# Pair 0's expert weights requested slot by slot, two sum slots released one product earlier, one low part moved ahead, fewer filler matmuls, and masked products written in a row

## The chip, the cores and the metric

The program runs on one core of one Trainium2 chip. The metric is the device time of one execution in microseconds (us), given as the median over several runs. The core has five engines with a queue of instructions each, and they meet only at semaphores: PE (TensorE, the matmuls; PEld are its weight loads), DVE (VectorE), ACT (ScalarE), POOL (GpSimd) and SP (SyncE, which here only issues DMA transfers).

## The reference, cut to what matters

A decoder trunk of two layers works on 512 tokens of width 1024 in float32. Each layer adds three things to the residual stream: a token mixer (layer 0 a Conformer convolution, layer 1 gated linear attention, GLA), a cross attention to 256 memory tokens, and a hierarchical mixture of experts (MoE).

```
att = sum_k q[i,k] * k[j,k] * decay           # GLA, in chunks of 64 tokens, 4 heads
o   = att @ v + (q * exp(b)) @ state          # masked product + product with the state of the chunk before
state = exp(b_last) * state + k_dec^T @ v

g_sel = argmax(h @ w_grp + b_grp)             # MoE: 4 groups of 8 experts, one group per token
two best experts of that group, softmax gates
y = (silu(x @ w_gate[e]) * (x @ w_up[e])) @ w_down[e]     # 1024 -> 512 -> 1024, 32 experts
x = x + sum of gate * y over the two experts
```

## The kernel before

**The ring.** All large weights pass through `ring`, six slots of 2 MB. SP walks through the tiles in a fixed order and, before it requests a tile, waits for the semaphore of the matmul group that was the last to use the slot (`release`). Before the MoE of a layer the six slots hold, in the order in which pair 0 of the experts takes them over: `xq` 0 and `xq` 1 (they give way to the two `gate` matrices), `xo` 0 and the sum tile `mix_w` (to the two `up` matrices), the sum tile `mix_x` and `xo` 1 (to the two `down` matrices).

**Sum tiles and products.** The square projections around the MoE are computed from seven products of quarter matrices, `product(u, s, ...)` with s from 1 to 7 (they are shown under L716 in the profile). Four sums of the weight quarters lie in `mix_w`, four sums of the input quarters in `mix_x`. In `xo(l)` the last user of both tiles is the projection `mixed_xo[l][1]`, whose products are written in the order 6, 7, 4, 5, 3; product 3 reads a weight quarter and the input itself. `pair_loads` requests the weights of one pair of experts; for pair 0 it waits for both slots of a kind and then requests four half matrices.

**Entry of the MoE.** The router ends in `xo`; its second half of tokens runs on DVE as `second[0]` (first expert), `second[1]` (second expert) and `second[2]` (places). `high` (ACT) and `low` (DVE) split the transposed activations into a high and a low float32r part (`hhi`, `hlo`), in eight turns. On PE, `moe(l)` calls `moe_segment(l, 0, True)`, which is `opening(0)`: 16 matmuls with `hhi`, then 16 with `hlo` (L1031), the latter after `low(l, 5)`. Then come four filler matmuls `keep_busy(4, 2)` (L646), the count of the second half of tokens `counted(l, 1)` (L905, L910), which needs `hot_ready` of both experts, the count of all tokens (L1179), `opening(1)`, and the first gate product (`up`, L952), which needs pair 0's `gate` weights. The `up` weights are needed 32 matmul rows later, the `down` weights (L980) after that.

**Steady MoE.** There are 16 pairs. A slot is requested again as soon as PE has read it (`gate_full`, `up_full`, `y_full`), so the transfers follow PE.

**GLA outputs.** `outputs(h)` runs once for each of the four heads. For each of four blocks of 128 tokens it writes one masked product (L1254, `masked`, 128 output rows) and two products with the state (L1260, 64 output rows each, alternating between the lower and the upper half of the output rows; the first chunk has none). ACT (`roots`, L2043) and DVE (`gated`, L2758 and L2763) take the results out, and PE's `turned(h)` (L1271) transposes what they wrote. DVE's `states(h, ...)` (L2744, L2747) makes the states that `outputs(h)` waits for, and stands behind `gated(2)` in DVE's queue for the second part of head 3.

A matmul of the program in float32 shows as two PE rows in the trace, so "x16" of L716 is eight matmuls.

Of the kernel before, what the change touches and what calls it, by code (L numbers as in the profile page):

```python
# [26 lines left out]
P = 128  # L27
# [155 lines left out]
def build(nc, a, out):  # L183
# [3 lines left out]
    n = 0  # L187
# [15 lines left out]
    with ExitStack() as ctx:  # L203
# [378 lines left out]
        def _(pe):  # L582
# [167 lines left out]
            def attention(l):  # L750
                def scores(n):
                    h = HEAD_ORDER[n]
                    for j in ((2, 3), (5, 4))[h % 2]:
                        pe.wait_ge(*read(("mix", mixed_xq[l][h // 2].no, j)))
                    for sp in range(2):
                        b = take(("s", l, n, sp))
                        for st in range(2):
                            t = 2 * sp + st
                            mm = group(bank(b, st * NMEM, (st + 1) * NMEM),
                                       lambda j: qT[:, 2 * h + j, t * P:(t + 1) * P],  # L760
                                       lambda j: kT[:, 2 * h + j, :], 2)
                        mm.then_inc(bank_full[b], 1)

                def turn(n):
                    pe.wait_ge(p_ready, 8 * l + 2 * n + 2)
                    for mc in range(2):
                        transposes(("pt", l, n, mc),
                                   [probs[:, (2 * n + t // 2) % 4, t % 2, mc * P:(mc + 1) * P] for t in range(TT)])

                def values(n):  # L770
                    h = HEAD_ORDER[n]
                    for mc in range(2):
                        pe.wait_ge(*read(("pt", l, n, mc)))
                    for c in (2 * h, 2 * h + 1):
                        b = take(("o", l, c))
                        group(bank(b), lambda mc: vM[:, mc, c * P:(c + 1) * P],
                              lambda mc: pT[n % 2][mc], 2).then_inc(bank_full[b], 1)

                ni = 2 + 3 * l
                u0, u1 = mixed_xq[l]  # L780
                product(u0, 1, hT, lambda k: wait_h(pe, ni, k))
                product(u0, 2, hT, lambda k: wait_h(pe, ni, 4 + k))
                product(u0, 6, hT)
                product(u0, 7, hT)
                norm_sums(ni, 7)
                for j in (5, 4, 3):
                    product(u0, j, hT)
                plan.width = 5
                plan.next = 2
                product(u1, 1, hT)  # L790
                if l == 0:
                    for j in range(4):
                        pe.wait_ge(*read(("k", l, j)))
                        pe.wait_ge(*read(("v", l, j // 2, j % 2)))
                else:
                    pe.wait_ge(s_back, 16)
                scores(0)
                product(u1, 2, hT)
                scores(1)
                product(u1, 6, hT)  # L800
                product(u1, 7, hT)
                turn(0)
                product(u1, 5, hT)
                turn(1)
                values(0)
                product(u1, 4, hT)
                values(1)
                product(u1, 3, hT)
                scores(2)
                scores(3)  # L810
                for kind in MIXED:
                    release[tile_no[(l, kind, 3 - l)]] = ("mix", mixed_xo[l][1].no, 3)

                def ready(k):
                    pe.wait_ge(*read(("o", l, k)))

                product(mixed_xo[l][0], 1, oT, ready)
                turn(2)
                product(mixed_xo[l][1], 1, oT, None, (0,))
                turn(3)  # L820
                values(2)
                values(3)
                product(mixed_xo[l][1], 1, oT, None, (1,))
                for i in range(2):
                    product(mixed_xo[l][i], 2, oT, lambda k: ready(4 + k))
# [344 lines left out]
            def moe(l):  # L1170
                for b in (4, 5, 6, 7):
                    pe.wait_ge(bank_read[b], plan.uses[b])
                moe_segment(l, 0, True)
                keep_busy(4, 2)
                counted(l, 1)
                b = take(("ct", l), 2)
                for t in range(TT):
                    for j in range(2):
                        mm = pe.matmul(bank(b, 0, NE), onesR[:, :], hotR[j][:, t, :], start=(t == 0 and j == 0),  # L1179
                                       stop=(t == TT - 1 and j == 1))  # L1180
                mm.then_inc(bank_full[b], 1)
                worst = moe_segment(l, 0)
                branches.append(nc.cur_bb)
                pe.br_cond(worst > SL, f"pe_more{l}", f"pe_on{l}")
                nc.switch_bb(f"pe_on{l}")
# [61 lines left out]
            def outputs(h):  # L1247
                pe.wait_ge(*read(("att", h)))
                pe.wait_ge(state_done, (NCH - 1) * (h + 1))
                for j in range(2):  # L1250
                    take(("go_ps", h, j), 6 + j)
                for t in range(TT):
                    b, col = 6 + t // 2, 256 * (t % 2)
                    mm = pe.matmul(bank(b, col, col + 256), masked[h % 2][:, t, :], vG[:, t, h * 256:(h + 1) * 256],  # L1254
                                   start=True, stop=False, skip_group_check=True)
                    for c in (2 * t, 2 * t + 1):
                        if c == 0:
                            continue
                        lo = CH * (c % 2)
                        mm = pe.matmul(PS[lo:lo + CH, b * BANK + col:b * BANK + col + 256],  # L1260
                                       R5[:, h * T + c * CH:h * T + (c + 1) * CH], state[:, (c - 1) * 256:c * 256],
                                       start=False, stop=True, skip_group_check=True)
                    if t % 2:
                        mm.then_inc(bank_full[b], 1)
# [89 lines left out]
        def _(sp):  # L1354
# [19 lines left out]
            def pair_loads(l, p, first_wait, r):  # L1374
                g = seg[l]
                main = first_wait is not None
                for kind, key in enumerate(("gate_full", "up_full", "y_full")):
                    if first_wait is not None and not p:
                        for e in range(2):
                            sp.wait_ge(*first_wait[2 * kind + e])  # L1380
                    if first_wait is not None and whole(p):
                        if kind < 2:
                            sp.wait_ge(g[key], 2 * p)
                        else:
                            sp.wait_ge(g[key], p)
                        for e in range(2):
                            slot = pair_slot(l, 2 * kind + e)
                            w = a[("moe_w_gate", "moe_w_up", "moe_w_down")[kind]][l, 2 * p + e]
                            sp.dma_start(ring[:, slot, :], w.rearrange("(p k) n -> p (k n)", p=P)).then_inc(ring_ld[slot][0], 16)
                        continue  # L1390
                    for h in range(2):
                        if p or first_wait is None:
                            if kind < 2:
                                sp.wait_ge(g[key], 2 * NP * r + (2 * p - 1 + h))
                            elif h == 0:
                                sp.wait_ge(g[key], YS * r + p)
                        for e in range(2):
                            slot = pair_slot(l, 2 * kind + e)
                            w = a[("moe_w_gate", "moe_w_up", "moe_w_down")[kind]][l, 2 * p + e]
                            nk = C if kind < 2 else FC  # L1400
                            w = w.rearrange("(p k) n -> p k n", p=P)[:, h * nk // 2:(h + 1) * nk // 2, :]
                            done = ring_ld[slot][h] if main else ov_ld[l][kind]
                            sp.dma_start(dst_half(slot, h).rearrange("p (k n) -> p k n", k=nk // 2),
                                         w).then_inc(done, 16)
# [696 lines left out]
        def _(dve):  # L2101
# [332 lines left out]
            def xo(l):  # L2434
# [32 lines left out]
                make_onehot(seg[l], 0, slice(0, 2), 1)  # L2467
                low(l, 3)
                low(l, 4)
                second[0]()  # L2470
                low(l, 5)
                second[1]()
                second[2]()

# [397 lines left out]
```

## Time and profile before

| what | value |
|---|---|
| median of 3 runs | 1782.4 us (1780.67 to 1782.74) |
| time of the profiled execution | 1781.85 us |
| span of the profiled execution | 1780.1 us |
| PE busy | 1753.8 us, 99% of the span |
| PEld, DVE, ACT, POOL busy | 63%, 43%, 22%, 22% |
| HBM read | 472.05 MB, mean 268 GB/s over the span, about 427 GB/s inside both MoE stages |

The span is what the trace covers; the 1.75 us between it and the time of the same execution lie around it. Busy time of PE counts a matmul from its start to a modelled end, so 99% says that PE hardly ever stands still, not that each of its rows is as short as it could be. Layer 0's MoE begins near 437 us, the GLA outputs run from 1034 to 1102 us, and layer 1's MoE begins near 1298 us.

### The profile page before, as it was taken

The page shows a single profiled execution, that of the slowest core. Times are in us where ns is not written, and L with a number is a line of the kernel's source. Part 1 is how long each engine was busy: PE and PEld are TensorE (multiplying, and loading weights), DVE is VectorE, ACT ScalarE, POOL GpSimd, SP SyncE. Part 2 cuts the span into 40 slices and gives each one's busy share as a digit, 9 for nine tenths or more (in the row PEclk, how much of TensorE's full clock was granted, in tenths as well). Part 3 has the DMA queues.
Part 4 walks back from the last instruction along what each step waited for, and adds up shares of the span by engine and source line. Part 5 has one row for each costly group of instructions (what it writes and reads, how often), then busy time and mean ns, then how long its engine had stood idle before and what let it go on. Part 6 is the DMA issues. An engine that isn't in the chain of part 4 may idle for free. (4 is left out here: it accounts for less than half of the span.)

```text
span 1780.1 us, 21520 instructions
## 1 busy us (share of the span) xinstructions
PE 1753.8 (99%) x8704; PEld 1119.3 (63%) x8704; DVE 772.4 (43%) x1405; ACT 387.2 (22%) x705; POOL 392.3 (22%) x243
## 2 busy tenths in 40 slices
PE   9999999999999999999999999999999999999997
PEld 7486888887545454545478877887755454545443
DVE  4999853555223232323247524445523232323234
ACT  2343511222111111111135233121211111111112
POOL 2678874330000000000064322523100000000001
PEclk9999999999999999999999999999999999999998
DMA  9124451105999999999961212202299999999994
GB/s 311 47 95 142 143 189 48 77 22 212 396 425 427 427 427 426 428 428 422 420 239 50 95 48 95 95 1 99 85 391 429 422 427 427 426 428 428 427 420 190
DMA packets 71927, 477.74 MB, mean 268 GB/s; under 512 B 5454, under 2 KB 9980, under 8 KB 40716
## 3 DMA queue, kind: packets, MB, share of 16 engines
q1 hardware_dynamic: 70044, 470.09, 64.6%
q0 software_dynamic: 736, 3.15, 0.6%
q10 hardware_dynamic: 1040, 3.03, 0.4%
q8 instruction: 73, 1.20, 0.3%
q14 instruction: 34, 0.28, 0.0%
HBM read 472.05 MB, written 4.19 MB: 268 GB/s over the span
## 5 line engine op out<-in xcount | busy, mean ns | idle before, releaser
L716 PE MATMUL PS<-ring 128*128 128x256 f32 (+1 forms) x1472 | 313.6, 372 | 2.9 <-DVE hT L2163 2.3
L716 PEld LDWEIGHTS PS<-ring 128*128 128x128 f32 x1472 | 270.1, 192 | 41.6 <-issue 8.0
L952 PE MATMUL PS<-ring,hT 128*64 128x512 f32 x1024 | 223.5, 593 | 1.0 <-DMA ring<-in_moe_w_up 1.0
L952 PE MATMUL PS<-ring,xg 128*64 128x512 f32 x1024 | 223.0, 592 | 0.3 <-DMA ring<-in_moe_w_up 0.3
L980 PE MATMUL PS<-ring,hT 128*64 128x512 f32 x960 | 212.6, 595 | 0.0
L2375 DVE TENSOR_TENSOR xT<-PS,xT 128x512 f32<-128x512 f32 x256 | 158.4, 682 | 52.2 <-PE PS L994 52.2
L2403 DVE SCALAR_TENSOR_TENSOR hT<-hT,small,PS 128x512 f32<-128x512 f32 x32 | 23.9, 748 | 361.8 <-PE PS L952 361.8
L1584 POOL TENSOR_TENSOR ring<-ring 128x1024 f32<-128x1024 f32 x18 | 43.4, 2410 | 565.8 <-DMA ring<-in_gla_w_in 482.2
L952 PEld LDWEIGHTS PS<-ring,xg 128*64 128x64 f32 x1024 | 74.5, 137 | 146.1 <-issue 146.1
L952 PEld LDWEIGHTS PS<-ring,hT 128*64 128x64 f32 x1024 | 74.3, 137 | 144.7 <-issue 144.3
L980 PEld LDWEIGHTS PS<-ring,hT 128*64 128x64 f32 x960 | 66.3, 137 | 122.1 <-issue 119.9
L2389 DVE TENSOR_TENSOR ylo<-PS,yhi 128x1024 fp32r<-128x1024 f32 (+1 forms) x32 | 38.1, 1192 | 209.3 <-ACT yhi L1834 202.9
L2558 DVE SCALAR_TENSOR_TENSOR PS<-RU,R,PS 128x512 f32<-128x512 f32 x168 | 111.9, 749 | 0.0
L994 PE MATMUL PS<-onehotT,yhi 128*128 128x512 f32 x256 | 105.4, 412 | 1.2 <-DVE xT L2375 1.2
L1647 POOL TENSOR_TENSOR dg<-hT 128x512 f32<-128x512 f32 x1 | 1.3, 1277 | 477.3 <-ACT hT L2080 477.3
L994 PE MATMUL PS<-onehotT,ylo 128*128 128x512 f32 x256 | 101.2, 395 | 0.0
L716 PE MATMUL PS<-hT,ring 128*128 128x256 f32 x384 | 85.6, 379 | 0.0
L716 PEld LDWEIGHTS PS<-hT,ring 128*128 128x128 f32 x384 | 72.8, 190 | 11.1 <-issue 1.4
L1825 ACT ACTIVATE hT<-PS 128x512 f32<-128x512 f32 x32 | 19.2, 599 | 265.0 <-PE PS L1001 265.0
L1593 POOL TENSOR_TENSOR ring<-ring 128x1024 f32<-128x1024 f32 x18 | 46.8, 2597 | 132.4 <-PE PS L716 132.2
L2163 DVE TENSOR_TENSOR xT<-PS,xT 128x512 f32<-128x512 f32 x56 | 38.6, 689 | 85.4 <-PE PS L716 85.2
L1009 PE MATMUL PS<-onehot,hhi 128*128 128x256 f32 x448 | 73.6, 286 | 0.0
(338 smaller groups left out, 2284.4 us busy)
## 6 DMA issues: line engine op xcount, KB each, us to landing
ring<-in_moe_w_gate SPq DMA_DIRECT2D x48, 2048.0 KB, 15.2
ring<-in_moe_w_up SPq DMA_DIRECT2D x48, 2048.0 KB, 18.5
ring<-in_moe_w_down SPq DMA_DIRECT2D x48, 2048.0 KB, 12.7
ring<-in_moe_w_gate SPq DMA_DIRECT2D x32, 1024.0 KB, 13.8
ring<-in_moe_w_up SPq DMA_DIRECT2D x32, 1024.0 KB, 16.0
ring<-in_moe_w_down SPq DMA_DIRECT2D x32, 1024.0 KB, 13.7
ring<-in_xa_w_kv SPq DMA_DIRECT2D x16, 1024.0 KB, 7.3
ring<-in_gla_w_in SPq DMA_DIRECT2D x12, 1024.0 KB, 10.1
```

The lines of the kernel that those rows point to most:

```text
L716: mm = pe.matmul(bank(b, wide * a, wide * a + wide), lhs, rhs, start=(s in (1, 2, 7) and a == 0 and k == 0), stop=(a == parts[-1] and k == 3),
L952: mm = pe.matmul(PS[e * SL:(e + 1) * SL, kind * BANK:(kind + 1) * BANK], x[:, k, (2 * (p % 2) + e) * SL:(2 * (p % 2) + e + 1) * SL], ring[ ...
L980: mm = pe.matmul(PS[e * SL:(e + 1) * SL, (2 + half) * BANK:(3 + half) * BANK], hidT[:, k, e * SL:(e + 1) * SL], ring[:, pair_slot(l, 4 + e ...
L994: mm = pe.matmul(bank(b), w[:, c * P:(c + 1) * P], onehotT[(p - 1) % 2][:, :], start=(w is yhi), stop=(w is ylo))
L1009: mm = pe.matmul(bank(b, (c - c0) * 256, (c - c0 + 1) * 256), h[:, t, c * P:(c + 1) * P], onehot[:, q % 2, t, :], start=(h is hhi and t == 0),
L1584: pool.tensor_tensor(w_sum(u, 1), quarter(u, 1, 1), quarter(u, 1, 0), ALU.add).then_inc(w_mixed, 1)
L1593: pool.tensor_tensor(quarter(u, 0, 1), quarter(u, 0, 1), w_sum(u, 2), ALU.subtract).then_inc(w_last, 1)
L2163: dve.tensor_tensor(d, product_bank(u, s), d, ALU.add).then_inc(bank_read[plan.at[key][0]], 1)
L2375: dve.tensor_tensor(xT[:, c, :], bank(UNIT_BANK[b]), xT[:, c, :], ALU.add).then_inc(g[f"x_read{b}"], 1)
L2389: dve.tensor_tensor(ylo[:, cols], PS[:, 2 * BANK + cols.start:2 * BANK + cols.stop], yhi[:, cols].bitcast(F32), ALU.subtract).then_inc(g[" ...
L2403: dve.scalar_tensor_tensor(hidden, sil, gcol, bank(1), ALU.mult, ALU.mult).then_inc(g["hidden_ready"], 1)
L2558: ins = dve.scalar_tensor_tensor(acc, src, w, acc, ALU.mult, ALU.add)
```

## The change

Four edits. The weights of pair 0 are requested expert by expert: each wait is followed by the two halves of that one matrix. The two sum tiles count as free after product 5 of `mixed_xo[l][1]`, no longer after product 3. `low(l, 5)` stands ahead of `second[0]`, and one filler matmul is left of four. In `outputs(h)` the four masked products stand in a row ahead of the seven products with the state; because two blocks share a PSUM bank, only the first of each bank now carries the start flag.

```diff
-                    release[tile_no[(l, kind, 3 - l)]] = ("mix", mixed_xo[l][1].no, 3)
+                    release[tile_no[(l, kind, 3 - l)]] = ("mix", mixed_xo[l][1].no, 5)
...
-                keep_busy(4, 2)
+                keep_busy(1, 2)
...
                 for t in range(TT):
                     b, col = 6 + t // 2, 256 * (t % 2)
-                    mm = pe.matmul(bank(b, col, col + 256), masked[h % 2][:, t, :], vG[:, t, h * 256:(h + 1) * 256],
-                                   start=True, stop=False, skip_group_check=True)
+                    pe.matmul(bank(b, col, col + 256), masked[h % 2][:, t, :], vG[:, t, h * 256:(h + 1) * 256],
+                              start=(t % 2 == 0), stop=False, skip_group_check=True)
+                for t in range(TT):
+                    b, col = 6 + t // 2, 256 * (t % 2)
                     for c in (2 * t, 2 * t + 1):
...
-                    if first_wait is not None and not p:
+                    if main and not p:
                         for e in range(2):
                             sp.wait_ge(*first_wait[2 * kind + e])
+                            slot = pair_slot(l, 2 * kind + e)
+                            w = a[("moe_w_gate", "moe_w_up", "moe_w_down")[kind]][l, e]
+                            nk = C if kind < 2 else FC
+                            w = w.rearrange("(p k) n -> p k n", p=P)
+                            for h in range(2):
+                                sp.dma_start(dst_half(slot, h).rearrange("p (k n) -> p k n", k=nk // 2),
+                                             w[:, h * nk // 2:(h + 1) * nk // 2, :]).then_inc(ring_ld[slot][h], 16)
+                        continue
...
                 low(l, 4)
+                low(l, 5)
                 second[0]()
-                low(l, 5)
                 second[1]()
```

PE, the outputs of GLA head 0 (`AT` holds the masked attention, `memT` the states, `R` the decayed queries, `RC` the values):

```order
 L716 MATMUL PS<-ring 128x256 x16
-L1254 MATMUL PS<-RC,AT 128x256
-L1260 MATMUL PS<-memT,R 64x256
-L1254 MATMUL PS<-RC,AT 128x256
-L1260 MATMUL PS<-memT,R 64x256 x2
-L1254 MATMUL PS<-RC,AT 128x256
-L1260 MATMUL PS<-memT,R 64x256 x2
-L1254 MATMUL PS<-RC,AT 128x256
-L1260 MATMUL PS<-memT,R 64x256 x2
+L1254 MATMUL PS<-RC,AT 128x256 x4
+L1262 MATMUL PS<-memT,R 64x256 x7
 L716 MATMUL PS<-ring,hT 128x256 x8
```

The same eleven matmuls remain; the output shape now changes from 128 to 64 rows once in a head, where it changed back and forth four times.

DVE before the change, from the low parts 3 and 4 of layer 0 through the first to the second expert of the second half of tokens (`hlo` is the low part, `hotR` the chosen expert):

```order
L2306 TENSOR_TENSOR onehot<-iota,ptab 128x256 x2
L2232 TENSOR_TENSOR hlo<-PS,hhi 128x32x16
L2232 TENSOR_TENSOR hlo<-PS,hhi 128x16x32
L2263 RECIPROCAL small<-small 128x2
...
L2286 TENSOR_TENSOR rt<-rt 128x2
L2232 TENSOR_TENSOR hlo<-PS,hhi 128x16x32
L2256 TENSOR_TENSOR rt<-rt 128x64
```

The same place in the changed kernel:

```order
L2316 TENSOR_TENSOR onehot<-iota,ptab 128x256 x2
L2242 TENSOR_TENSOR hlo<-PS,hhi 128x32x16
L2242 TENSOR_TENSOR hlo<-PS,hhi 128x16x32 x2
L2273 RECIPROCAL small<-small 128x2
...
L2296 TENSOR_TENSOR rt<-rt 128x2
L2266 TENSOR_TENSOR rt<-rt 128x64
```

The low part 5 moved from behind the chain of the first expert (16 operations, from the reciprocal on) to its front.

SP before the change, the requests for pair 0 in layer 0 with the semaphores that each waits for (`bank_full` is raised by the last product that used a slot):

```order
L1403 DMA ring<-in_moe_w_gate 128x2048 [waits bank_full5,bank_full0]
L1403 DMA ring<-in_moe_w_gate 128x2048 x3
L1403 DMA ring<-in_moe_w_up 128x2048 [waits bank_full5,bank_full7]
L1403 DMA ring<-in_moe_w_up 128x2048 x3
L1403 DMA ring<-in_moe_w_down 128x2048 [waits bank_full5]
L1403 DMA ring<-in_moe_w_down 128x2048 x3
```

The same requests in the changed kernel:

```order
L1388 DMA ring<-in_moe_w_gate 128x2048 [waits bank_full0]
L1388 DMA ring<-in_moe_w_gate 128x2048
L1388 DMA ring<-in_moe_w_gate 128x2048 [waits bank_full5]
L1388 DMA ring<-in_moe_w_gate 128x2048
L1388 DMA ring<-in_moe_w_up 128x2048 [waits bank_full7]
L1388 DMA ring<-in_moe_w_up 128x2048
L1388 DMA ring<-in_moe_w_up 128x2048 [waits bank_full5]
L1388 DMA ring<-in_moe_w_up 128x2048
L1388 DMA ring<-in_moe_w_down 128x2048 [waits bank_full5]
L1388 DMA ring<-in_moe_w_down 128x2048
L1388 DMA ring<-in_moe_w_down 128x2048 [waits bank_full5]
L1388 DMA ring<-in_moe_w_down 128x2048
```

Each matrix now has a wait of its own; the number of transfers and their sizes stay.

## Rows read from the trace of the kernel before

**Rows 1.** Waits of PE: waiting line, releaser, us in total, times, longest.

```profile
PE PS L1031 <- DVE hlo L2232: 3.6, 2, 1.9
PE PS L952 <- DMA ring<-in_moe_w_up: 1.3, 4, 0.6
```

**Rows 2.** Timeline of PE, entry of layer 0's MoE: start, us, operation, rows, idle before.

```profile
423.04 2.08 PE L1031 MATMUL PS<-onehot,hhi 128*128 128x256 f32 x16
426.97 3.34 PE L1031 MATMUL PS<-onehot,hlo 128*128 128x256 f32 x16 [1.85 <-DVE hlo L2232]
430.11 1.45 PE L646 MATMUL PS<-ones,ident 128*128 128x128 f32 x8
431.32 0.28 PE L905 MATMUL PS<-hotR,triR 128*128 128x64 f32 x1
...
437.36 5.37 PE L952 MATMUL PS<-ring,hT 128*64 128x512 f32 x24
```

**Rows 3.** Timeline of PE, entry of layer 1's MoE.

```profile
1284.98 2.13 PE L1031 MATMUL PS<-onehot,hhi 128*128 128x256 f32 x16
1288.91 2.17 PE L1031 MATMUL PS<-onehot,hlo 128*128 128x256 f32 x16 [1.79 <-DVE hlo L2232]
1290.92 1.05 PE L646 MATMUL PS<-ones,ident 128*128 128x128 f32 x8
1291.73 0.28 PE L905 MATMUL PS<-hotR,triR 128*128 128x64 f32 x1
```

**Rows 4.** Windows, `hlo` rows of both entries: busy times, granted clock, DMA share, GB/s.

```profile
427.00:430.10 3.10, 3.10 (x16) 3.10 (x17) 0.94 (x5) 0.00 (x0) 0.00 (x0) 0.59 1.01 420
1288.90:1290.90 2.00, 1.99 (x16) 1.99 (x17) 0.98 (x5) 0.00 (x0) 0.00 (x0) 1.00 1.02 387
```

**Rows 5.** Timeline of DVE, the router's second half in layer 0.

```profile
420.05 1.28 DVE L2232 TENSOR_TENSOR hlo<-PS,hhi 128x512 fp32r<-128x512 f32 x2
422.15 0.17 DVE L2263 RECIPROCAL small<-small 128x2 f32<-128x2 f32 x1 [0.82 <-ACT small L1703]
...
426.23 0.68 DVE L2232 TENSOR_TENSOR hlo<-PS,hhi 128x512 fp32r<-128x512 f32 x1
...
427.60 0.23 DVE L2259 SCALAR_TENSOR_TENSOR hotR<-rt,iota 128x64 fp32r<-128x64 f32 x1
```

**Rows 6.** Timeline of ACT, the high parts 4 and 5 of layer 0.

```profile
419.50 1.08 ACT L1764 ACTIVATE hhi<-PS 128x512 fp32r<-128x512 f32 x2 [0.19 <-PE PS L727]
```

**Rows 7.** Timeline of PE, outputs of GLA head 2 and what stands around.

```profile
1077.00 3.62 PE L716 MATMUL PS<-ring,hT 128*128 128x256 f32 x16
1080.45 0.59 PE L1254 MATMUL PS<-RC,AT 128*128 128x256 f32 x2
1080.98 0.65 PE L1260 MATMUL PS<-memT,R 128*64 128x256 f32 x2
1081.55 0.70 PE L1254 MATMUL PS<-RC,AT 128*128 128x256 f32 x2
1082.18 0.65 PE L1260 MATMUL PS<-memT,R 128*64 128x256 f32 x4
1082.76 0.70 PE L1254 MATMUL PS<-RC,AT 128*128 128x256 f32 x2
...
1085.19 1.14 PE L1242 MATMUL PS<-RC,EB 64*128 64x256 f32 x8
```

**Rows 8.** Timeline of PE, router logits of layer 1: eight rows of 64 outputs.

```profile
1262.58 1.08 PE L846 MATMUL PS<-hT,wr 128*64 128x256 f32 x8
```

**Rows 9.** Timeline of DVE, the last states of GLA head 3.

```profile
1091.07 1.51 DVE L2747 SCALAR_TENSOR_TENSOR memT<-memT,small,PS 128x256 f32<-128x256 f32 x3 [0.52 <-PE PS L1242]
```

**Rows 10.** Timeline of SP, first `up` requests of layer 0's pair 0.

```profile
417.90 1.97 SPq L1403 DMA_DIRECT2D ring<-in_moe_w_up  x4
```

**Rows 11.** Windows of PE alone, just after layer 0's MoE begins: PE busy, clock, DMA share, GB/s.

```profile
438.00:441.00 3.00, 3.00 (x18) 1.00 0.47 197
```

**Rows 12.** Weight loads of the products with the state: count, ns min/median/max, first and last start.

```profile
L1260 PEld LDWEIGHTS PS<-memT,R x56: 132/134/136, 1034.6 to 1097.0; 128*64 128x64 f32 x56
```

## The prediction

> **What bounds the kernel now.** I read the busy times first: PE is busy in 99% of the span, so time is won only by taking work or waiting off PE. I then read PE's waits, to see where it still stands. The longest group that this change can reach is the `hlo` half of `opening(0)`, which waits for a low part on DVE, once in each layer; the other of interest is the wait for `up` weights in the MoE, four times in all [rows 1]. Next I read the timelines of PE around both MoE entries [rows 2, 3] with the granted clock [rows 4], and that of the GLA outputs [rows 7]. In the GLA outputs PE waits for nothing, but the reader should look at start-to-start times there: two rows of a masked product stream in about 0.43 us elsewhere, and here each such piece takes 0.53 to 0.63 us. Last I read DVE, ACT and SP where PE would meet them if it came earlier [rows 5, 6, 9, 10].
>
> **Part 1, the low part and the fillers.** In layer 0 the `hhi` rows end at 423.04 + 2.08 = 425.12 and the first count row starts at 431.32: 6.20 us [rows 2]. Inside lie a wait of 1.85 us, sixteen `hlo` rows and eight filler rows. The wait is for low part 5, which DVE runs from 426.23 to 426.91, behind the chain of the first expert [rows 5]. Its input, high part 5, was done on ACT at 419.50 + 1.08 = 420.58 [rows 6]. DVE ends low parts 3 and 4 at 421.33 and then idles 0.82 us until the reciprocal at 422.15 [rows 5]. A low part takes 0.68 us alone, and 0.64 us in a pair, so it fits into that idle time: the chain of the first expert is not late, and low part 5 is done near 422.0, three us ahead of PE. The wait goes, in both layers.
>
> What PE does then: sixteen `hlo` rows at full clock take 1290.92 − 1288.91 = 2.01 us, and eight filler rows 1291.73 − 1290.92 = 0.81 us, so the two that are left take 0.20 us [rows 3]. From the end of the `hhi` rows to the first count row that is 2.2 us. Layer 0: 6.20 − 2.2 = 4.0 us. Layer 1: 1284.98 + 2.13 = 1287.11 to 1291.73 is 4.62 us, less 2.2 gives 2.4 us [rows 3]. Layer 0 gains more because, behind the same kind of wait, its `hlo` rows ran at a granted clock of 0.59, in layer 1 at 1.00 [rows 4]; without the wait I expect full clock in both. **Part 1 is 6.4 us.**
>
> Is the cover of the fillers needed? They stood ahead of the count, which needs the second expert. In layer 0 that is ready at 427.60 + 0.23 = 427.83, and 0.6 us earlier when low part 5 no longer stands in the chain: 427.2 [rows 5]. PE comes to the count at 425.12 + 2.2 = 427.3. So nothing is late next; if it were, the price is at most the 0.6 us of filler that went. Behind the count DVE's places, one-hot tables and low parts 7 and 6 follow PE's count at the same distance as before.
>
> **Part 2, the masked products in a row.** The block of head 2 runs from 1080.45 to 1085.19, 4.74 us [rows 7]; the other three heads repeat it to 0.01 us. A piece of one masked product takes 0.53 us the first time and 0.63 us (1081.55 to 1082.18) when it follows products of 64 output rows; a piece of two products with the state takes 0.58 us (1082.18 to 1082.76) [rows 7]. In a stream without changes of shape, sixteen rows of 128x256 take 1080.45 − 1077.00 = 3.45 us, 0.216 us a row, 0.43 us a product [rows 7]. So four masked products in a row: 0.53 + 3 × 0.43 = 1.83 us. For the seven products with the state I take the nearest rows, other products of 64 output rows: eight rows last 1.08 us [rows 8] where four last 0.65 us [rows 7], so four more rows cost 0.43 us. Fourteen rows: 0.58 + 10 × 0.108 = 1.65 us. Together 3.48 us, a gain of 1.26 us in a head. Bounds: if the 64-row products gain nothing from standing in a row, 14 × 0.58 / 4 = 2.03 us and the gain is 0.88; if the changes of shape are not what costs, it is 0. I take 1.26, because [rows 7] has both kinds of piece longer than its stream.
>
> This gain is kept where PE has nothing else to wait for: heads 0, 1 and 3. For head 2 something is late next. DVE makes the last states of head 3 after an idle of 0.52 us [rows 9]; before that it is held by `gated(2)`, which follows ACT's chain of gates and roots, and that chain starts ahead of head 2's outputs and does not move with them. So these states, done at 1091.07 + 1.51 = 1092.58, can come only 0.52 us earlier [rows 9], and PE stands close behind them. Of head 2's 1.26 us I keep 0.6, the 0.52 and a little slack; the rest becomes a new wait at head 3's first masked product. **Part 2 is 3 × 1.26 + 0.6 = 4.4 us**, bounds 0 and 3.2 below, 5.0 above (no new wait).
>
> **Part 3, the loads.** Before, the `up` and `down` weights of layer 0's pair 0 leave SP together from 417.90 on [rows 10]. In 438 to 441 us the DMA share falls to 0.47: all four matrices are in by about 439.4, and the DMA engines have nothing left to do until PE frees a slot [rows 11]. PE starts the gate products at 437.36 and reaches the `up` weights after 32 rows, 32 / 24 of 5.3 us or 7.1 us later, at 444.4 [rows 2]. With part 1 it comes 4.0 us earlier, at 440.4. So the weights were never late, and are not late even without this edit; requesting them earlier makes them lie longer. Behind SP's waits stand only the same pair's other requests and pair 1's, which wait for PE in any case. Product 5 instead of 3 moves two requests by a few us, into DMA time that was idle. I cost part 3 at nothing; its cover is the 5 us by which `up` was early, about 1 us of which is left without the edit.
>
> **Sum.** 1781.85 − 6.4 − 4.4 = 1771.05, say **1771.1 us**, against the profiled execution's own time (span 1780.1 and 1.75 around it). The median of the runs shown is 0.55 us higher; the forecast for a median is then up to 1771.6.
>
> **Rivals.** *A, the DMA stream is the bound in the MoE, and the entry's gain is handed back.* For it: PE waits for `up` weights four times [rows 1]. Against it: the waits are 1.3 us in two stages together, and the stream did not run through from pair 0, it stood half idle in 438 to 441 us and went on when PE freed slots [rows 11]. If it held, only part 2 is left: 1781.85 − 4.4 = 1777.5. Chance 0.06.
>
> *B, the clock falls all the same.* Three fillers fewer leave PE with less to do at the entry. In layer 0 the clock was down for `hlo` and fillers, 3.14 + 1.21 us where layer 1 took 2.01 + 0.81 [rows 2, 3]: 1.5 us. If it falls in both layers, 3.0 us of the gain are lost: 1774.1. For it: layer 0 shows it after a mere 1.85 us of standing still. Against it: it fell behind a wait which is now gone. Chance 0.10. The Trainium skill, "TensorE: Matmul & The Clock Gate", Part 1, says that the throttled state is the default and that activity releases it, which speaks against taking fillers away; by that rule the result would be this rival's, and the trace agrees only in so far as the fall followed a wait.
>
> *C, the changes of shape cost nothing by themselves*, and the longer pieces are pipeline ends that remain: part 2 gives 0, 1781.85 − 6.4 = 1775.4. For it: a piece's excess of 0.10 us is there even at the first masked product, which follows rows of its own shape. Chance 0.10.
>
> *D, slower: seven products in a row expose their weight loads.* Each load of 64 columns takes 0.13 us [rows 12], and without masked products between them each row could cost load plus stream, 0.13 + 0.216 = 0.35 us: 14 × 0.35 = 4.9 us, a head 1.83 + 4.9 = 6.7, 2.0 us slower, four heads 7.9 us: 1781.85 − 6.4 + 7.9 = 1783.4. It turns the sign once a head costs more than 4.74 + 6.4 / 4 = 6.34 us. Against it: eight rows of that shape last 1.08 us, 0.13 each, with their loads [rows 8]. Chance 0.04. The Trainium skill, "TensorE: Matmul & The Clock Gate", Part 3, says that a weight load overlaps running matmuls only where the row group differs; these products differ in the column group alone, so by that rule D would hold, and [rows 8] disagree.
>
> *E, the change does little*, because a stall that I don't see takes the place of both: about 1780. Chance 0.04.
>
> **How the numbers follow.** The forecast has 0.66: both parts, with its own range 1769.5 to 1772.7 (part 2 between 3.2 and 5.0, part 1 within half a us, the median's 0.55). The range for 8 in 10 reaches to B and C and leaves out A, D and E above (0.14) and little below: **1769 to 1776**. A measurement of this kernel can tell 0.2%, 3.6 us, from no change. The forecast, B and C are faster by more, 0.86; A stands at 4.4 us and goes mostly there too (0.03); the rest of A and E are the same, 0.07; D is slower only by a little and stands for anything worse, 0.04.
>
> **What would show it.** The `hlo` rows should follow the `hhi` rows without a wait in both layers, at clock 1.00, and the first count row should come 2.2 us after them. A GLA head should take about 3.5 us from its first masked to its last state product, with two kinds of rows and one seam. Ahead of head 3 a new wait of 0.5 to 0.7 us for DVE's states should stand. `up` and `down` of pair 0 should land 10 us and more ahead of their first row, and pairs 1 to 15 take as long as before. The prediction is wrong if the `hlo` rows still wait (low part 5 late on ACT), if a head stays above 4.4 us, or if the waits for `up` weights late in the MoE grow by about 4 us.

## The result, and the profile after

The changed kernel takes 1770.6 us in the median of 6 runs (1770.21 to 1772.41), the kernel before 1781.84 us beside it: ratio 0.9939, 95% interval 0.9926 to 0.9952. The forecast was 1771.1 us. The profiled span falls from 1780.1 to 1770.1 us.

PE's waits, with the same columns as [rows 1]: the wait for the low part is gone from the list, the waits for `up` weights are still there, and a new one stands at the masked products (L1254), for which the profile names no engine.

```profile
PE PS L646 <- POOL iota L1478: 2.8, 1, 2.8
...
PE PS L952 <- DMA ring<-in_moe_w_up: 2.0, 3, 0.9
...
PE PS L1254 <- issue: 0.4, 1, 0.4
```

The entry of layer 0's MoE on PE, beside [rows 2]:

```profile
423.75 2.08 PE L1031 MATMUL PS<-onehot,hhi 128*128 128x256 f32 x16
425.66 2.08 PE L1031 MATMUL PS<-onehot,hlo 128*128 128x256 f32 x16
427.58 0.38 PE L646 MATMUL PS<-ones,ident 128*128 128x128 f32 x2
427.72 0.28 PE L905 MATMUL PS<-hotR,triR 128*128 128x64 f32 x1
427.83 0.49 PE L910 MATMUL PS<-hotR,onesR 128*128 128x64 f32 x3
428.16 0.28 PE L905 MATMUL PS<-hotR,triR 128*128 128x64 f32 x1
...
433.77 5.37 PE L952 MATMUL PS<-ring,hT 128*64 128x512 f32 x24
```

From the first `hhi` row to the first gate product it was 437.36 − 423.04 = 14.32 us [rows 2] and is 433.77 − 423.75 = 10.02 us: 4.30 us less. The `hlo` rows take the short form that only layer 1 had before, at full clock. The windows of both entries (busy times, granted clock, DMA share, GB/s, as in [rows 4]):

```profile
425.60:427.60 2.00, 2.00 (x19) 2.00 (x19) 1.76 (x9) 0.80 (x3) 0.00 (x0) 1.00 1.00 414
1280.10:1282.10 2.00, 2.00 (x19) 2.00 (x19) 1.76 (x9) 0.76 (x3) 0.00 (x0) 1.00 1.02 416
```

In layer 1 the first `hhi` row starts at 1278.20 and the first count row at 1282.23, 4.03 us where it was 1291.73 − 1284.98 = 6.75 us [rows 3]: 2.7 us less. On DVE low part 5 now fills the idle time ahead of the reciprocal, which shrinks from 0.82 us [rows 5] to 0.22:

```profile
420.75 1.88 DVE L2242 TENSOR_TENSOR hlo<-PS,hhi 128x512 fp32r<-128x512 f32 x3
422.85 0.17 DVE L2273 RECIPROCAL small<-small 128x2 f32<-128x2 f32 x1 [0.22 <-ACT small L1713]
...
427.69 0.22 DVE L2269 SCALAR_TENSOR_TENSOR hotR<-rt,iota 128x64 fp32r<-128x64 f32 x1
```

The outputs of GLA heads 2 and 3 on PE, beside [rows 7]. Eleven matmuls now make two groups of rows; head 3 starts after an idle of 0.43 us:

```profile
1075.01 1.89 PE L1254 MATMUL PS<-RC,AT 128*128 128x256 f32 x8
1076.83 1.94 PE L1262 MATMUL PS<-memT,R 128*64 128x256 f32 x14
1078.70 1.13 PE L1242 MATMUL PS<-RC,EB 64*128 64x256 f32 x8
...
1086.90 1.97 PE L1254 MATMUL PS<-RC,SS 128*128 128x256 f32 x8 [0.43 <-issue]
1088.79 1.94 PE L1262 MATMUL PS<-memT,R 128*64 128x256 f32 x14
1090.66 1.09 PE L1273 MATMUL PS<-ident,RK 128*128 128x128 f32 x8
...
1094.14 1.09 PE L1273 MATMUL PS<-ident,RK 128*128 128x128 f32 x8 [0.66 <-DVEq L2779]
```

Head 2 takes 1078.70 − 1075.01 = 3.69 us where it took 4.74 [rows 7]. The idle of 0.43 us counts from the modelled end of the row before it. From start to start, the eight rows of L716 ahead of head 3 took 1092.79 − 1090.96 = 1.83 us before and take 1086.90 − 1084.48 = 2.42 us now, so the new wait costs PE 0.59 us. DVE's last states of head 3 end at 1085.28 + 1.51 = 1086.79, and PE starts 0.11 us behind them; the idle of 0.52 us that DVE had ahead of them [rows 9] is down to 0.24:

```profile
1083.38 1.66 DVE L2773 SCALAR_TENSOR_TENSOR RK<-PS,small,RK 128x256 f32<-128x256 f32 x4
1085.28 1.51 DVE L2757 SCALAR_TENSOR_TENSOR memT<-memT,small,PS 128x256 f32<-128x256 f32 x3 [0.24 <-issue]
```

The requests of pair 0 in layer 0 on SP: the `up` group now begins at 393.66, where it began at 417.90 [rows 10].

```profile
393.66 20.87 SPq L1388 DMA_DIRECT2D ring<-in_moe_w_up  x4
414.57 4.79 SPq L1388 DMA_DIRECT2D ring<-in_moe_w_down  x4
437.46 4.99 SPq L1413 DMA_DIRECT2D ring<-in_moe_w_gate  x4
```

The DMA engines are empty before PE frees the first slot: share 0.00 in a stretch where pair 0 was still loading before.

```profile
434.00:437.00 3.00, 3.00 (x16) 1.01 (x14) 0.70 (x7) 0.50 (x2) 0.00 (x0) 1.00 0.00 0
```

### The profile page after: what moved, and what is told of

It reads as the page before. It is cut to its first block and busy times, and to the rows that moved or that the text cites. A ratio compares the mean times of both kernels' runs of the same rounds, so it can differ in the third digit from the quotient of the medians.

```text
span 1770.1 us, 21490 instructions
## 1 busy us (share of the span) xinstructions
PE 1747.1 (99%) x8692; PEld 1118.8 (63%) x8692; DVE 772.0 (44%) x1405; ACT 387.2 (22%) x705; POOL 392.4 (22%) x243
## 5 line engine op out<-in xcount | busy, mean ns | idle before, releaser
L716 PE MATMUL PS<-ring 128*128 128x256 f32 (+1 forms) x1472 | 313.7, 372 | 2.9 <-DVE hT L2173 2.3
L716 PEld LDWEIGHTS PS<-ring 128*128 128x128 f32 x1472 | 270.2, 192 | 41.7 <-issue 8.0
L716 PE MATMUL PS<-hT,ring 128*128 128x256 f32 x384 | 85.6, 379 | 0.0
L716 PEld LDWEIGHTS PS<-hT,ring 128*128 128x128 f32 x384 | 72.8, 190 | 11.1 <-issue 1.4
```

The lines of the kernel that those rows point to most:

```text
L716: mm = pe.matmul(bank(b, wide * a, wide * a + wide), lhs, rhs, start=(s in (1, 2, 7) and a == 0 and k == 0), stop=(a == parts[-1] and k == 3),
```

## The experiments

Ten kernels. A ratio is to the kernel before, on the same chip. The three versions under "What the GLA rows cost" ran once each and are read from their traces alone.

### Each part alone

The loads alone: the first and the fourth hunk of the diff above.

```diff
-                    release[tile_no[(l, kind, 3 - l)]] = ("mix", mixed_xo[l][1].no, 3)
+                    release[tile_no[(l, kind, 3 - l)]] = ("mix", mixed_xo[l][1].no, 5)
...
-                    if first_wait is not None and not p:
+                    if main and not p:
...
```

> The kernel before with the loads alone (pair 0 requested slot by slot, sum slots free after product 5). My theory: pair 0's weights were never late, so the time is that of before, ratio 1.000 within 0.001, and in the trace only the up and down requests start earlier. The rival, that the earlier transfers carry part of the gain because the MoE is bound by its DMA stream: 2 us or more faster, ratio 0.999 or less, with fewer PE waits for up weights late in the MoE.

Measured: 1.0003 (0.9994 to 1.0012). The `up` requests go out at 392.97, as in the changed kernel, and the DMA engines are already empty from about 430 us on, but PE enters the MoE at the same distance as before. The loads alone are worth nothing, and no rival in which they carry the gain survives.

The entry alone: low part 5 and the fillers.

```diff
-                keep_busy(4, 2)
+                keep_busy(1, 2)
...
+                low(l, 5)
                 second[0]()
-                low(l, 5)
```

> The kernel before with low part 5 moved and one filler instead of four, nothing else. My theory: the wait ahead of the hlo rows goes in both layers and the first count row comes 1.9 us after the hhi rows; 4.3 us gained in layer 0 and 2.7 in layer 1, together 7.0 us, ratio 0.9961. The rival that the gain is handed back to the DMA stream: the entry is shorter, but PE waits for up weights grow by as much, ratio near 1.000.

Measured: 0.9964 (0.9950 to 0.9977), 6.4 us of 1781.8, a little less than the two entries gain in the profile: they are 433.52 − 423.39 = 10.13 us and 1291.38 − 1281.30 = 10.08 us long, 4.2 and 2.8 us shorter than before. No wait for pair 0's weights appears, although they were requested as late as before: the cover held without part 3, too. PE's waits for `up` weights were 2.6 us in this profile, all of them past 800 us in layer 0 or past 1320 us in layer 1:

```profile
PE PS L952 <- DMA ring<-in_moe_w_up: 2.6, 4, 1.5
```

These waits follow the edits a little. In the four profiles in which PE still waits for low part 5 (the kernel before and the versions with the loads, the fillers or the masked products alone) they are 1.3, 1.1, 1.5 and 1.0 us; in the eight without that wait they are 1.4 to 2.6 us, 2.0 in the mean. So a small part of what rival A describes does happen: of the 7 us by which PE comes earlier, about 0.8 us returns as waits for `up` weights. With one profile for each version the size is only an estimate.

The masked products in a row alone, the third hunk.

```diff
-                    mm = pe.matmul(bank(b, col, col + 256), masked[h % 2][:, t, :], vG[:, t, h * 256:(h + 1) * 256],
-                                   start=True, stop=False, skip_group_check=True)
+                    pe.matmul(bank(b, col, col + 256), masked[h % 2][:, t, :], vG[:, t, h * 256:(h + 1) * 256],
+                              start=(t % 2 == 0), stop=False, skip_group_check=True)
+                for t in range(TT):
+                    b, col = 6 + t // 2, 256 * (t % 2)
```

> The kernel before with the masked products in a row, nothing else. My theory: each GLA head falls from 4.74 to 3.7 us, 0.4 us come back as a wait ahead of head 3, together 3.4 us gained, ratio 0.9981. If the changes of shape cost nothing of their own and the gain in the changed kernel came from elsewhere, the heads stay at 4.7 us and the ratio is 1.000.

Measured: 0.9983 (0.9974 to 0.9992), 3.0 us; the heads take 3.69 us and head 3 waits 0.42 us. The three parts multiply to 1.0003 × 0.9964 × 0.9983 = 0.9950, inside the interval of the whole change.

### The entry, taken apart

```diff
+                low(l, 5)
                 second[0]()
-                low(l, 5)
```

> The kernel before with low part 5 moved and all four fillers kept. My theory, that the wait is the larger part: the hlo rows follow the hhi rows at once in both layers, the first count row comes 0.6 us later than with one filler, 5.8 us gained where both edits gain 6.4 to 7.0, ratio 0.9967. The rival that the fillers are the larger part: 2 us or less.

Measured: 0.9967 (0.9956 to 0.9979). Its entry on PE has no wait, and all fillers at full clock:

```profile
423.56 2.13 PE L1031 MATMUL PS<-onehot,hhi 128*128 128x256 f32 x16
425.53 2.08 PE L1031 MATMUL PS<-onehot,hlo 128*128 128x256 f32 x16
427.45 1.05 PE L646 MATMUL PS<-ones,ident 128*128 128x128 f32 x8
428.26 0.28 PE L905 MATMUL PS<-hotR,triR 128*128 128x64 f32 x1
```

```diff
-                keep_busy(4, 2)
+                keep_busy(1, 2)
```

> The kernel before with one filler instead of four, low part 5 not moved. My theory: the wait of 1.8 us stays in both layers, 0.6 us of filler go in each (0.9 where the clock has fallen), ratio 0.9993, within noise. The rival that fillers hold the clock up: the rows behind the wait run below full clock in both layers and the entry is not shorter.

Measured: 1.0000 (0.9988 to 1.0011). In the trace the way from the first `hhi` row to the first gate product is 437.18 − 423.44 = 13.74 us in layer 0 and 12.14 in layer 1, 0.6 and 0.7 us less than before, too little for the timing to tell. The wait stays, and in layer 0 so does the fallen clock:

```profile
427.37 3.20 PE L1031 MATMUL PS<-onehot,hlo 128*128 128x256 f32 x16 [1.79 <-DVE hlo L2232]
430.37 0.63 PE L646 MATMUL PS<-ones,ident 128*128 128x128 f32 x2
```

So the moved low part carries the entry, and the fillers give what they last, 0.6 to 0.7 us a layer in the traces.

**The clock.** Four profiles have the wait in layer 0: the kernel before and the versions with the loads alone, the fillers alone and the masked products alone. In three of them the granted clock fell behind it: its mean over the `hlo` rows is 0.59 [rows 4], 0.60 and 0.62, because they begin at 2.4 GHz (1.00) and go on at 1.2 GHz (0.50). The two levels in the kernel before (busy times, granted clock, DMA share, GB/s):

```profile
426.90:427.50 0.60, 0.53 (x4) 0.53 (x5) 0.53 (x4) 0.00 (x0) 0.00 (x0) 1.00 1.06 423
427.60:430.00 2.40, 2.40 (x13) 2.40 (x13) 0.45 (x2) 0.00 (x0) 0.00 (x0) 0.50 0.99 416
```

The fourth, with the masked products alone, waited as long and kept full clock:

```profile
426.07 2.18 PE L1031 MATMUL PS<-onehot,hlo 128*128 128x256 f32 x16 [1.85 <-DVE hlo L2234]
428.09 1.05 PE L646 MATMUL PS<-ones,ident 128*128 128x128 f32 x8
```

Layer 1 never fell in these four. About 1.5 us of layer 0's 4.3 are therefore a gain over the profiled execution, not over every one. Where the wait is gone, no profile of this study shows the clock down in the entry. The same difference between executions shows near 185 us, where PE waits 2.2 to 2.3 us for DVE in all twelve profiles: behind that wait the granted clock is 0.50 in seven of them, the kernel before and the changed one included, and 1.00 in five, among them the version with the masked products alone. First the kernel before, then that version:

```profile
186.00:188.00 2.00, 2.00 (x11) 2.00 (x11) 2.00 (x4) 0.13 (x1) 1.86 (x2) 0.50 0.03 8
186.00:188.00 2.00, 2.00 (x21) 2.00 (x20) 2.00 (x5) 0.65 (x3) 1.86 (x2) 1.00 0.04 8
```

The Trainium skill, "TensorE: Matmul & The Clock Gate", Part 1, says that the point at which the clock changes varies between runs of one kernel. These profiles differ by more than that, namely in whether it falls at all behind the same wait.

### What the GLA rows cost

Two masked products, then the products with the state of that bank, twice in a head:

```diff
-                for t in range(TT):
+                for two in range(2):
+                    for t in (2 * two, 2 * two + 1):
...
+                    for t in (2 * two, 2 * two + 1):
```

> The changed kernel with the outputs of a head written bank by bank: two masked products, the three or four products with the state of that bank, and the same for the second bank. The streams are equal in all versions, 8 rows of 0.216 us for the masked products and four pairs of 0.43 us for the state, 3.46 us. If each change of output shape costs the same, 1.28 us over eight changes in the kernel before and 0.23 us over two in the changed one, four changes cost 0.46 to 0.64 us and a head takes 3.9 to 4.1 us. If only a run of four masked products or none gains, it is 3.7 or 4.7 us.

Measured, head 1 on PE:

```profile
1054.61 1.03 PE L1255 MATMUL PS<-RC,SS 128*128 128x256 f32 x4
1055.56 1.08 PE L1263 MATMUL PS<-memT,R 128*64 128x256 f32 x6
1056.57 1.13 PE L1255 MATMUL PS<-RC,SS 128*128 128x256 f32 x4
1057.63 1.08 PE L1263 MATMUL PS<-memT,R 128*64 128x256 f32 x8
1058.64 1.13 PE L1242 MATMUL PS<-RC,EB 64*128 64x256 f32 x8
```

1058.64 − 1054.61 = 4.03 us. Eight, four and two changes of shape give 4.74, 4.03 and 3.69 us over the same streams of 3.46 us: 0.16, 0.14 and 0.12 us a change in the mean, and each change saved brings 0.18 us from eight to four and 0.17 us from four to two. The cost follows the number of changes. The start flags are not its cause, since this version has the same as the changed kernel. Nor is it a wait of the products with the state for the masked product to which they add: one, two and four masked products in a row take 0.53 us [rows 7], 1055.56 − 1054.61 = 0.95 us and 1.82 us until the first product with the state starts, each time 0.1 us more than their stream of 0.43, 0.86 and 1.73 us, however far back that masked product lies. The products with the state take as long with three of them in a group (1.01 us) as with four: the upper half of the output rows holds two of them in both. The Trainium skill, "TensorEngine Tiling (Array Packing)", Key Properties, says that a change of the tiling mode drains the engine. The runs agree in that each change costs time, 0.12 to 0.18 us; the drain itself is not seen in a trace.

The products with the state in two column halves:

```diff
-                        mm = pe.matmul(PS[lo:lo + CH, b * BANK + col:b * BANK + col + 256],
-                                       R5[:, h * T + c * CH:h * T + (c + 1) * CH], state[:, (c - 1) * 256:c * 256],
-                                       start=False, stop=True, skip_group_check=True)
+                        for x in (0, 128):
+                            at = b * BANK + col + x
+                            mm = pe.matmul(PS[lo:lo + CH, at:at + 128],
+                                           R5[:, h * T + c * CH:h * T + (c + 1) * CH],
+                                           state[:, (c - 1) * 256 + x:(c - 1) * 256 + x + 128],
+                                           start=False, stop=True, skip_group_check=True)
```

> The changed kernel with each product with the state written as two products of 128 columns instead of one of 256: 28 rows a head instead of 14, the same columns in total. If each row of this shape costs its weight load, 0.134 us, whatever it streams, the run of state products grows from 1.87 to 3.75 us in a head. If the columns are what counts, it stays near 1.9 us, at most 2.1.

Measured in head 0:

```profile
1032.53 1.96 PE L1264 MATMUL PS<-memT,R 128*64 128x128 f32 x28
1034.42 3.72 PE L716 MATMUL PS<-ring,hT 128*128 128x256 f32 x16
```

28 rows take 1.89 us where 14 take 1.87: the columns count, not the rows or their loads. The guess that a row costs its weight load of 0.134 us, to which 1.87 / 14 happens to be equal, is wrong.

The products sorted by the half of the output rows:

```diff
+                for c in (2, 4, 6, 1, 3, 5, 7):
+                    t = c // 2
+                    b, col = 6 + t // 2, 256 * (t % 2)
+                    lo = CH * (c % 2)
...
+                    if c in (3, 7):
+                        mm.then_inc(bank_full[b], 1)
```

> The changed kernel with the seven products with the state sorted by the half of the output rows they write (three of the lower half, then four of the upper) instead of alternating. If the two halves work side by side when they alternate, sorting them lets one half work alone at 0.216 us a row and the run grows from 1.87 to about 3.0 us in a head. If the rows go one after the other anyway, it stays at 1.87 us.

Measured in head 0:

```profile
1031.19 2.43 PE L1260 MATMUL PS<-memT,R 128*64 128x256 f32 x14
1033.55 3.72 PE L716 MATMUL PS<-ring,hT 128*128 128x256 f32 x16
```

2.36 us, between the two expectations. Alternating does let the halves work side by side, since sorting costs 0.49 us; but sorted rows do not run strictly one behind the other either (that would be 14 × 0.216 = 3.0 us). The starts of the single rows in the trace show why. They form two chains with 0.216 us from row to row, six rows of the lower half and eight of the upper (the fourth and the eighth row of the latter raise the semaphores of the two banks, as the edit has it). The upper half starts at 1031.674 us, 0.49 us behind the lower half's 1031.186, and ahead of three lower rows that stand before it in the program. So the halves overlap even when sorted, and what sorting costs is the late start of the half with more work. What sets the 0.49 us is not shown. In the same kernel head 3 starts 1086.50 − 1074.62 = 11.88 us after head 2, in the changed kernel 1086.90 − 1075.01 = 11.89 us, although head 2 is half a us longer: PE's start of head 3 is pinned by DVE.

### The waits that are left

The wait for the states behind the masked products:

```diff
-                pe.wait_ge(state_done, (NCH - 1) * (h + 1))
                 for j in range(2):
                     take(("go_ps", h, j), 6 + j)
...
+                pe.wait_ge(state_done, (NCH - 1) * (h + 1))
                 for t in range(TT):
```

> The changed kernel with one edit more: in the outputs PE waits for the states behind the four masked products, not ahead of them, since those don't read the states. My theory: the new wait of 0.4 us ahead of head 3 is covered by the 1.8 us of masked products, the turned products of head 3 still wait about 0.7 us, and 0.4 us are gained on the changed kernel, ratio to the kernel before 0.9937, which the timing can't tell from the changed kernel, so the trace decides. The rival, that the wait is for the banks that DVE is still reading and not for the states: it stays at 0.4 us.

Measured: 0.9935 (0.9922 to 0.9949), and in its trace head 3 starts without a wait:

```profile
1072.98 1.89 PE L1253 MATMUL PS<-RC,AT 128*128 128x256 f32 x8
...
1082.44 1.99 PE L716 MATMUL PS<-RU,ring 128*128 128x256 f32 x8
1084.27 1.89 PE L1253 MATMUL PS<-RC,SS 128*128 128x256 f32 x8
1086.09 1.94 PE L1262 MATMUL PS<-memT,R 128*64 128x256 f32 x14
```

So the wait was for the states. Head 3 starts 1084.27 − 1072.98 = 11.29 us after head 2, 0.60 us less than in the changed kernel; the 0.4 us expected was the idle from the modelled end, not the time that the wait cost. That edit, head 3's outputs moved ahead of the half product, and no filler at all:

```diff
-            product(mixed_o[1], 1, goT, None, (0,))
             outputs(3)
             turned(2)
-            product(mixed_o[1], 1, goT, None, (1,))
+            product(mixed_o[1], 1, goT)
...
-                keep_busy(1, 2)
```

> The version with the late wait for the states, and two edits more: head 3's outputs start ahead of the half product of the output projection that stood before them, and the last filler goes in both layers. My theory: the masked products of head 3 now wait 0.4 us for the banks that DVE empties, the half product covers the 0.7 us for which the turned products of head 3 waited, together 0.3 to 0.4 us less than with the late wait alone, and 0.3 us less for the fillers; 1769.5 us where the changed kernel takes 1770.6, ratio to the kernel before 0.9931. The rival: waits move on and nothing is gained, ratio 0.9935 or more.

Measured: 1769.42 us (1768.94 to 1770.47), ratio 0.9930 (0.9917 to 0.9944), the fastest version here, though the changed kernel's interval overlaps. The wait of the turned products is covered, but the masked products now wait 0.66 us for the banks, not 0.4, so the reordering itself gives only about 0.2 us:

```profile
1083.52 1.97 PE L1252 MATMUL PS<-RC,SS 128*128 128x256 f32 x8 [0.66 <-DVE RK L2771]
1085.41 1.94 PE L1261 MATMUL PS<-memT,R 128*64 128x256 f32 x14
1087.29 1.09 PE L1272 MATMUL PS<-ident,RK 128*128 128x128 f32 x8
1088.22 3.62 PE L716 MATMUL PS<-RU,ring 128*128 128x256 f32 x16
1091.67 1.04 PE L1272 MATMUL PS<-ident,RK 128*128 128x128 f32 x8
```

## Why the prediction was right, and where its terms were off

**Part 1** was priced at 6.4 us, 4.0 and 2.4. The profiles show 4.30 and 2.7 to 2.8, and the timing of the version with the entry alone 6.4 us. The mechanism held: low part 5 fitted into DVE's idle time, the count did not wait for the second expert, and the clock stayed up. Each layer's term was 0.3 us too small, because I counted the modelled end of the `hhi` rows (2.08 us) although the next rows start 1.91 us after them, so the way to the count is 1.89 us and not 2.2. That the timing agrees with the price is partly luck: the entries gain 7.1 us, and about 0.8 us of waits for `up` weights, priced at nothing, come back. Executions of the kernel before whose clock did not fall leave less to gain, too.

That the count did not wait is luck as well. I had PE reach it 0.1 us behind the second expert. With the shorter way PE is ahead: its first count row starts at 427.72, and the second expert is ready at 427.69 + 0.22 = 427.91. Nothing waits because `counted` asks for the experts one after the other (`pe.wait_ge(hot_ready[j], ...)` stands inside its loop): the rows that start at 427.72 need the first expert alone, those of the second start at 428.16.

**Part 2** was priced at 4.4 us; the profiles show 3.4 us from head 0's first masked product to the end of head 3's turned products (1101.85 − 1034.08 = 67.77 before, 1095.07 − 1030.73 = 64.34 after). The mis-sized term is the seven products with the state: 1.65 us by my slope, 1.87 measured. I let fourteen rows share two halves evenly. The upper half holds four of the seven products, so it alone takes 8 × 0.216 = 1.73 us, and a change of shape 0.14. The masked products came as priced (1.82 against 1.83). So a head gains 1.05 us and not 1.26. The new wait ahead of head 3 was foreseen, at 0.66 us, and costs 0.59 from start to start (an idle of 0.43), so that 0.46 us of head 2's gain are kept and not 0.6.

**Part 3** was priced at nothing and gives nothing (1.0003).

The errors point in opposite ways, so it is partly luck that the forecast lies only 0.5 us from the median. In the traces the edits give 4.30 + 3.43 + 2.77 = 10.5 us, less the 0.6 us by which PE needs longer for the rest of the two MoE stages (0.24 and 0.38 us): 9.9 us where the forecast has 10.8. The spans differ by 10.0 us, because two stretches that no edit reaches differ between the two executions: the changed kernel's profile is 0.7 us late ahead of the first entry, and 0.8 us shorter behind PE's last matmuls. The forecast's own range of 1769.5 to 1772.7 is not the sum of the bounds that it names; taken together they give 1770.0 to 1773.3. The measured 1770.6 us lies in both.

**The rivals.** A (the gain handed back to the DMA stream) falls with the entry alone, which keeps 6.4 us; only about 0.8 us goes the way that A describes. B (the clock falls all the same) did not happen in any profile without the wait; that the fall depends on the execution was not in the forecast. C (changes of shape cost nothing) falls with the heads of 4.74, 4.03 and 3.69 us. D (exposed weight loads) falls with the 28 loads of about 0.136 us each, 3.8 us together, that fit into 1.89 us beside the products. The rule on row groups that is cited with D from the Trainium skill, "TensorE: Matmul & The Clock Gate", Part 3, does not hold here for two column halves. E (little happens) falls with the ratio of 0.9939.

## What to carry to other kernels

Where one engine is busy all the time, count seams: matmuls of two output shapes that alternate can be regrouped, provided that the PSUM start flags still fit, and here six seams saved were 1.05 us of PE, about 0.17 us each. A small operation that stands at the end of a long dependent chain only because of the order in which it was written can often fill the idle time ahead of the chain. An earlier load is worth something only if the trace shows someone waiting for it.

## What the runs showed of the hardware that was not expected

A wait of 1.8 us on PE was followed by a fall of the granted clock from 2.4 to 1.2 GHz in three profiles, and by none in a fourth with the same wait and the same order on PE up to it; in layer 1 the same wait never did it. And products that use one half of the output rows each run side by side, so the half with more work sets the time: 14 rows of 256 columns and 28 rows of 128 columns took 1.87 and 1.89 us. Sorted by half, the fuller half started 0.49 us late, and the 14 rows took 0.49 us longer.
